# Token rows of the later pairs of jobs: an indirect transfer and transposes in place of products with the spread matrix

## What was changed

The tokens of the first pair are made as before. Then POOL adds `tok_hi` and `tok_lo` into float32 rows and stores them in a DRAM tensor `token_rows`. For each later pair the matmuls that make the slot weights carry one column more, the token's number; DVE turns it into an index, and POOL issues two indirect transfers of 128 rows each (4 KB a row) into `fetched`, which lies where `tok_hi` was. PE transposes these rows in four groups of four 128x128 blocks, ACT copies each group as the high part, and DVE subtracts to make the low part. The slot weights now come at the start of unit 11 and the groups at (unit, piece) (12, 0), (12, 2), (12, 4) and (13, 0). The loop over fetches on POOL is of fixed length, and a `memset` of the indices lets those of pairs that do not exist run in the last pair.

```diff
@@ -55,6 +55,8 @@
 PROLOGUE = 3
 MAX_JOBS = EXPERTS + 4
 LOGITS_BANK, COUNTS_BANK = 6, 7
+FIRST_WEIGHTS = 8
+FETCHED = {(12, 0): 0, (12, 2): 1, (12, 4): 2, (13, 0): 3}
 FILLERS = 16
 BIAS_W = 384
 WARM = 20
@@ -263,9 +265,9 @@
     return u // JOB_UNITS
-PAIR_GROUPS = 27
+PAIR_GROUPS = 24
 FIRST_GROUPS = 9
-PREP, EVEN, GATHER, SLOT_W, ODD, ODD_TAIL = 0, 2, 10, 18, 19, 10
+PREP, EVEN, SLOT_W, GATHER, ODD, ODD_TAIL = 0, 2, 10, 12, 16, 10
 MIXER_SUMS = 2 * DT
...
@@ -373,7 +376,9 @@
         job_sum = sb("job_sum", [P, 4, 4])
         job_place = sb("job_place", [P, 3, MAX_JOBS])
         job_weight = sb("job_weight", [P, 3, MAX_JOBS])
-        slot_w = sb("slot_w", [P, 6])
+        slot_w = sb("slot_w", [P, 9])
+        token_id = sb("token_id", [P, 4])
+        slot_token = sb("slot_token", [P, 2], mybir.dt.uint32)
         def over(name, at, words, end, dt=f32r):
@@ -397,6 +402,9 @@
         tok_hi_flat, at = over("tok_hi", rows_at, 3 * D, rows_end)
         tok_lo_flat, at = over("tok_lo", at, 3 * D, rows_end)
         tok_hi, tok_lo = (t[:, :].rearrange("p (n d) -> p n d", n=3) for t in (tok_hi_flat, tok_lo_flat))
+        fetched = [over(f"fetched{i}", rows_at + 4 * D * i, D, rows_end, f32)[0] for i in range(2)]
+        tok_sum_flat, at = over("tok_sum", rows_at + 12 * D, 3 * D, rows_end, f32)
+        tok_sum = tok_sum_flat[:, :].rearrange("p (n d) -> p n d", n=3)
         spread_flat, at = over("spread", q_at, 3 * 2 * SLOT, q_end)
         spread = spread_flat[:, :].rearrange("p (n i c) -> p n i c", n=3, i=2)
         turned_flat, at = over("turned", at, 2 * TOK, q_end)
...
@@ -795,6 +811,21 @@
                 if l == 0:
                     layer_inputs(1)
                     bias_tiles(1)
+            pool.wait_ge(he_ready, DT)
+            nc.gpsimd.tensor_tensor(tok_sum[:, 0:2, :], tok_hi[:, 0:2, :].bitcast(f32), tok_lo[:, 0:2, :].bitcast(f32), ALU.add)
+            nc.gpsimd.tensor_tensor(tok_sum[0:DEC, 2, :], tok_hi[0:DEC, 2, :].bitcast(f32), tok_lo[0:DEC, 2, :].bitcast(f32), ALU.add
+                                    ).then_inc(rows_summed_up, 1)
+            pool.wait_ge(rows_summed_up, 1)
+            for n, (t0, rows) in enumerate(TILES):
+                pool.dma_start(token_rows[t0:t0 + rows, :], tok_sum[0:rows, n, :]).then_inc(rows_kept, 16)
+            pool.wait_ge(rows_kept, 48)
+            for p in range(MAX_JOBS // 2 - 1):
+                pool.wait_ge(slot_token_ready, p + 1)
+                if p:
+                    pool.wait_ge(rows_fetched, 32 * p)
+                for i in range(2):
+                    nc.gpsimd.indirect_dma_start(fetched[i][:, :], None, token_rows[:, :],
+                                                 bass.IndirectOffsetOnAxis(ap=slot_token[:, i:i + 1], axis=0)).then_inc(rows_fetched, 16)
             pool.wait_ge(y_out, DT)
             pool.dma_start(y_t.rearrange("(k p) t -> p k t", p=P), h[:, :, :]).then_inc(out_done, 16)
...
@@ -1054,6 +1085,13 @@
                     he = (he_hi, he_lo)[k // 2]
                     nc.scalar.activation(he[:, :, 2, :], he[:, :, 1, :], ACT.Copy).then_inc(he_moved, 1)
+            def fetched_high(p, g):
+
+                act.wait_ge(misc_full, p * PAIR_GROUPS + (FIRST_GROUPS + GATHER + g + 1))
+                i, half = g // 2, g % 2
+                nc.scalar.activation(he_hi[:, 4 * half:4 * half + 4, i, :],
+                                     misc_bank(GATHER + g).rearrange("p (k c) -> p k c", k=4), ACT.Copy).then_inc(he_high, 1)
+
             def unit(p, u, gathers=True):
                 for k in range(PIECES):
@@ -1062,9 +1100,9 @@
                     if (u, k) != (1, 0):
                         round_piece(p, piece_no(u, k))
                     after_piece(p, u, k)
-                    if gathers and (u == 11 and k >= 3 or u == 12 and k < 5):
-                        i = k - 3 if u == 11 else k + 3
-                        gathered(p, FIRST_GROUPS + GATHER + i, i)
+                    at = PIECES * u + k - 3
+                    if gathers and (at // PIECES, at % PIECES) in FETCHED:
+                        fetched_high(p, FETCHED[at // PIECES, at % PIECES])
                     if k == 3 and u:
                         hidden_rounded(p, u - 1)
                         if u in (8, 15):
...
@@ -1443,11 +1482,27 @@
             def wide(a):
                 return rs[:, a, :].rearrange("p (n o) -> p n o", o=1).broadcast_to([P, 3, EXPERTS])
-            def slot_weights(p, group):
+            def slot_weights(p, group, i):
                 dve.wait_ge(misc_full, p * PAIR_GROUPS + (group + 1))
-                nc.vector.tensor_reduce(slot_w[:, 0:4], misc_bank(group)[:, 0:8].rearrange("p (i c) -> p i c", i=4), AX.X, ALU.add
-                                        ).then_inc(slot_w_ready, 1)
+                c = slice(6 * i, 6 * i + 6) if group == FIRST_WEIGHTS else slice(0, 6)
+                ins = nc.vector.tensor_reduce(slot_w[:, 3 * i:3 * i + 3], misc_bank(group)[:, c].rearrange("p (a c) -> p a c", a=3),
+                                              AX.X, ALU.add)
+                if i:
+                    ins.then_inc(slot_w_ready, 1)
+
+            def slot_tokens(p):
+
+                dve.wait_ge(slot_w_ready, p * 2 + 3)
+                tokens = slot_w[:, 0:6].rearrange("p (i c) -> p i c", i=2)[:, :, 2]
+                nc.vector.tensor_copy(slot_token[:, :], tokens).then_inc(slot_token_ready, 1)
+
+            def fetched_low(p, g):
+
+                dve.wait_ge(he_high, p * 4 + (g + 1))
+                i, half = g // 2, g % 2
+                nc.vector.tensor_tensor(he_lo[:, 4 * half:4 * half + 4, i, :], misc_bank(GATHER + g).rearrange("p (k c) -> p k c", k=4),
+                                        he_hi[:, 4 * half:4 * half + 4, i, :].bitcast(f32), ALU.subtract).then_inc(he_ready, 1)
             def hidden(p, u):
...
@@ -1569,13 +1624,17 @@
             root2 = rs[:, 9, :].rearrange("p (n o) -> p n o", o=1).broadcast_to([P, 3, 2])
             done(nc.vector.tensor_copy(weight_now[:, :, :, 0], weight[:, :, 0:2]))
             done(nc.vector.tensor_copy(weight_now[:, :, :, 2], root2))
+            dve.wait_ge(ids_made, 1)
+            done(nc.vector.tensor_copy(weight_now[:, :, :, 4], token_id[:, 0:3].rearrange("p (n o) -> p n o", o=1).broadcast_to([P, 3, 2])))
+            done(nc.vector.memset(weight_now[:, :, :, 5].bitcast(f32), 0.0))
             settle()
             done(nc.vector.tensor_tensor(weight_now[:, :, :, 3], root2, weight_now[:, :, :, 2].bitcast(f32), ALU.subtract))
             nc.vector.tensor_tensor(weight_now[:, :, :, 1], weight[:, :, 0:2], weight_now[:, :, :, 0].bitcast(f32), ALU.subtract
                                     ).then_inc(spread_ready, 1)
             low_piece(0, 2)
-            slot_weights(0, SLOT_W - GATHER)
+            for i in range(2):
+                slot_weights(0, FIRST_WEIGHTS, i)
             low_piece(0, 3)
             done(nc.vector.tensor_copy(ident_r[:, :], ident[:, :]))
             done(nc.vector.tensor_scalar(rt[:, TILES_OVER, 0], pc[:, 24:32], float(SLOT), None, ALU.is_gt))
...
@@ -1657,8 +1716,13 @@
                             add_tile(p, first + 7, 7)
                 if u == 10 and k == 3 and not tail:
                     next_spread(p)
-                if u == 12 and k == 4 and not tail:
-                    slot_weights(p, FIRST_GROUPS + SLOT_W)
+                if u == 11 and k == 3 and not tail:
+                    for i in range(2):
+                        slot_weights(p, FIRST_GROUPS + SLOT_W + i, i)
+                    slot_tokens(p)
+                at = PIECES * u + k - 3
+                if not tail and (at // PIECES, at % PIECES) in FETCHED:
+                    fetched_low(p, FETCHED[at // PIECES, at % PIECES])
             def unit(p, u, tail=False):
@@ -1693,6 +1757,7 @@
             with dve.Fori(0, last_pair) as p:
                 for u in range(PROLOGUE, PROLOGUE + PAIR_UNITS):
                     unit(p, u)
+            nc.vector.memset(slot_token[:, :], 0).then_inc(slot_token_ready, MAX_JOBS // 2 - EXPERTS // 2)
             for u in range(PROLOGUE, PAIR_UNITS):
                 unit(last_pair, u, tail=True)
             low_piece(last_pair, piece_no(PAIR_UNITS, 0))
@@ -2000,12 +2065,20 @@
                                                spread[:, n, :, :].rearrange("p i c -> p (i c)"), start=(n == 0), stop=(n == 2))
                 give_misc(ins)
-            def slot_weights(group):
-
-                for i in range(2):
-                    for n in range(3):
-                        ins = nc.tensor.matmul(misc_bank(group)[:, 4 * i:4 * i + 4], spread[:, n, i, :], weight_now[:, n, i, :],
-                                               start=(n == 0), stop=(n == 2))
+            def slot_weights(group, i, c0=0):
+
+                for n in range(3):
+                    ins = nc.tensor.matmul(misc_bank(group)[:, c0:c0 + 6], spread[:, n, i, :], weight_now[:, n, i, :],
```

(61 more changed lines are left out.)

## The computation

```python
def moe(h, w_router, b_router, w1, w3, w2):
    logits = jnp.einsum('...d,de->...e', h, w_router).astype(jnp.float32) + b_router.astype(jnp.float32)
    top_v, top_i = lax.top_k(logits, TOP_K)              # TOP_K = 2
    top_w = jax.nn.softmax(top_v, axis=-1)
    combine = jnp.einsum('...k,...ke->...e', top_w, jax.nn.one_hot(top_i, N_EXPERTS, dtype=jnp.float32))
    y = None
    for e in range(N_EXPERTS):                           # N_EXPERTS = 8
        term = combine[..., e:e + 1].astype(h.dtype) * swiglu(h, w1[e], w3[e], w2[e])
        y = term if y is None else y + term
    return y                                             # swiglu: (silu(h @ w1) * (h @ w3)) @ w2, inner width 3584
```

## Where the time went without the edit

| | |
|---|---|
| time, median of 3 runs | 1819.39 us (1819.09 to 1821.34) |
| the profiled execution's own time, its span | 1818.46 us, 1816.7 us |
| PE busy | 1780.1 us, 98% of the span |
| PE weight loads busy | 1588.1 us, 87% |
| DVE busy | 1415.2 us, 78% |
| ACT busy | 1099.0 us, 60% |
| POOL busy | 72.9 us, 4% |
| chain that ended last | "issue" 66%, PE 27%, DVE 3%, ACT 2%, POOL 1% |
| DMA moved | 487.06 MB, mean 268 GB/s |
| granted TensorE clock, whole span | 0.99 |
| window 1040 to 1290 us: PE, DVE, ACT busy | 250.00, 216.98, 183.36 us |
| same window: clock, DMA share, rate | 1.00, 0.97, 352 GB/s |

### Profiler output for the unedited kernel

One profiled execution on the slowest core, in us unless ns is written; L12 is line 12 of the kernel. 1 busy time (PEld: TensorE's weight loads), 2 busy tenths in 40 slices (PEclk: granted clock), 3 DMA queues, 4 the chain that ended last, 5 costly groups with the idle time before them and its releaser, 6 DMA issues.

```text
span 1816.7 us, 27550 instructions
## 1 busy us (share of the span) xinstructions
PE 1780.1 (98%) x10502; PEld 1588.1 (87%) x10502; DVE 1415.2 (78%) x1504; ACT 1099.0 (60%) x1068; POOL 72.9 (4%) x99
## 2 busy tenths in 40 slices
PE   9999999999999999999999999999999999999995
PEld 9899999999998999988888888888888888888884
DVE  6675667777765856779898889897888988988984
ACT  5455455333445344477777777777777777777772
POOL 2151000000000400000000000000000000000000
PEclk9999999999999999999999999999999999999998
DMA  9846545555443545469999999999999999999990
GB/s 342 278 145 216 167 151 166 172 162 163 163 161 123 161 140 165 162 206 378 372 361 344 337 341 368 372 348 322 362 341 382 363 340 338 354 362 367 352 353 27
DMA packets 253168, 487.06 MB, mean 268 GB/s; under 512 B 8160, under 2 KB 97280, under 8 KB 252784
## 3 DMA queue, kind: packets, MB, share of 16 engines
q1 hardware_dynamic: 248736, 467.87, 73.3%
q0 software_dynamic: 4304, 17.42, 2.7%
HBM read 477.38 MB, written 7.88 MB: 267 GB/s over the span
## 4 chain that ended last, share of the span: by engine, by line
issue 66%; PE 27%; DVE 3%; ACT 2%; POOL 1%; DMA 0%; SPq 0%; DVEq 0%; POOLq 0%
PE psum L1935 8%; PE psum L1937 8%; PE psum L1936 8%; POOL attn L789 1%; DVE w_lo L1150 1%; PE psum L1911 0%; PE psum L1910 0%; PE psum L1909 0%; ACT w_hi L821 0%; ACT attn L905 0%; DVE h_lo L1156 0%; DMA ring<-in_w_in 0%; PE psum L1814 0%; DVE attn L1262 0%; PE psum L1745 0%
## 5 line engine op out<-in xcount | busy, mean ns | idle before, releaser
L1438 DVE TENSOR_TENSOR e_lo<-ring,e_hi 128x2048 fp32r<-128x2048 f32 x224 | 511.7, 2290 | 76.8 <-ACT e_hi L1016 76.7
L1016 ACT ACTIVATE e_hi<-ring 128x2048 fp32r<-128x2048 f32 x224 | 429.8, 1919 | 162.6 <-PE psum L2049 162.6
L1150 DVE TENSOR_TENSOR w_lo<-ring,w_hi 128x1024 fp32r<-128x1024 f32 x218 | 267.2, 1231 | 165.0 <-ACT w_hi L821 163.3
L1935 PE MATMUL psum<-h_hi,w_hi 128*128 128x288 f32 x1248 | 373.4, 299 | 6.7 <-DVE w_lo L1150 3.4
L1936 PE MATMUL psum<-h_lo,w_hi 128*128 128x288 f32 x1248 | 369.9, 296 | 0.0
L1937 PE MATMUL psum<-h_hi,w_lo 128*128 128x288 f32 x1248 | 368.6, 295 | 0.0
L821 ACT ACTIVATE w_hi<-ring 128x1024 fp32r<-128x1024 f32 x218 | 229.9, 1057 | 212.2 <-PE psum L1937 191.6
L2047 PE MATMUL psum<-e_hi,he_hi 128*128 128x512 f32 x896 | 356.3, 398 | 0.2 <-ACT he_lo L1022 0.2
L2048 PE MATMUL psum<-e_lo,he_hi 128*128 128x512 f32 x896 | 351.7, 393 | 0.0
L2049 PE MATMUL psum<-e_hi,he_lo 128*128 128x512 f32 x896 | 351.7, 393 | 0.0
L1438 DVE TENSOR_TENSOR e_lo<-spare,e_hi 128x2048 fp32r<-128x2048 f32 x112 | 256.4, 2292 | 46.4 <-ACT e_hi L1016 46.0
(11 more groups left out here) (303 smaller groups left out, 1995.2 us busy)
## 6 DMA issues: line engine op xcount, KB each, us to landing
ring<-in_e_w SPq DMA_DIRECT2D x224, 1024.0 KB, 5.5
spare<-in_e_w SPq DMA_DIRECT2D x112, 1024.0 KB, 6.1
ring<-in_w_in SPq DMA_DIRECT2D x56, 1024.0 KB, 5.2
ring<-in_w SPq DMA_DIRECT2D x33, 1024.0 KB, 5.3
ring<-in_w_branch SPq DMA_DIRECT2D x12, 1024.0 KB, 5.1
ring<-in_w_out SPq DMA_DIRECT2D x8, 1024.0 KB, 5.3
bias_ext<-attn POOLq DMA_DIRECT2D x2, 2048.0 KB, 9.7
bias<-bias_ext POOLq DMA_DIRECT2D x2, 1536.0 KB, 12.3
```

The lines of the kernel that those rows point to most:

```text
L1016: nc.scalar.activation(e_hi[split_buffer(c)][:, :], expert_ring[s][:, 0:PIECE_W], ACT.Copy).then_inc(piece_rounded, 1)
L1150: nc.vector.tensor_tensor(low, src, high.bitcast(f32), ALU.subtract).then_inc(split, 1)
L1438: nc.vector.tensor_tensor(e_lo[buf][:, :], expert_ring[s][:, 0:PIECE_W], e_hi[buf][:, :].bitcast(f32), ALU.subtract).then_inc(piece_split, 1)
L1935: nc.tensor.matmul(bank(name), high, src[0][:, k, :], start=(k == 0), stop=False)
```

## Timing with the edit

The edit hardly moved the run time (-0.30%).

The kernel with the change takes 1813.65 us (median of 12 runs, 1811.17 to 1816.74); the kernel before takes 1819.45 us (12 runs, 1815.88 to 1821.78). The ratio is 0.9970, with a 95% interval of 0.9961 to 0.9979: faster by 5.8 us between the medians, where 11.4 were forecast. The profiled execution took 1814.30 us, with a span of 1812.6 us.

A forecast was written before the change was run, and what follows sets the result against it. PE was taken to bound the experts: 5.7 us removed less 1.5 added gains 4.2 us a pair, 12.6 in three, against about 0.5 us added once, with the fetch hidden. Forecast 1808 us, range 1804 to 1815.

The forecast's parts named there:

- PE sets the time in the stretch of the experts: Experts, window 1040 to 1290 us: PE always busy, ACT released by PE, never a transfer; PE time removed leaves the total.
- The forecast's condition, that nothing new has to be waited for: Experts: PE time taken out between two pieces comes off the total only if no new wait arises.
- Eight groups of gather matmuls cost 5.7 us a pair: PE, removed per pair: seven groups of six gather matmuls at 0.70 us and one at 0.79, 5.7 us.
- four groups of transposes cost 1.5 us: PE, added per pair: four groups of four 128x128 transposes at 0.35 us, 1.4 us, say 1.5.
- Added once, ahead of the first pair: a few small DVE operations on the routing path, about 0.5 us: Routing path before the first pair: a few small DVE operations add about 0.5 us once, by estimate.
- DVE has room for more: DVE, per pair: four added subtractions fit, since DVE is busy 216.98 of 250 us.
- The two indirect transfers of a pair take 8 to 12 us and just fit: Fetch from piece (11, 0) to first transposes: 1 MB with 256 descriptors takes 8 to 12 us, within about 13.9.
- The strongest way to the other side: Fetch: rows land about 20 us after indices, PE stands 6 us a pair, 1825 us; slower by over 0.2%: 0.06.

## Looking back

### Why the prediction was wrong

**The main cause.** The change takes 5.8 us off, where 11.4 were forecast. It gains 11.8 us on PE and loses 4.1 of them at the start of the experts, because POOL's two additions that make the token rows hold up DVE just where PE waits for DVE. With the additions left out (the rows stored without their low part) the kernel took 1808.39 us, 10.7 us under the kernel before, where the change as made took 1813.65, 5.8 under. The trace shows the hold: beside POOL's addition of 128x2048 (4.60 us) and the second one (4.44 us), a DVE subtraction took 6.71 us instead of 2.28 and a cast 2.42 instead of 0.22; without the additions both lengths came back, and of the 4.07 us lost 0.07 were left.

Step by step:

- PE sets the time in the stretch of the experts, so what leaves PE leaves the total: right. Over the three fetches and between them the kernel after gained 11.76 us on the kernel before. The forecast's condition, that nothing new has to be waited for, did not hold at the start of the experts: there PE waited 3.53 us in three waits for DVE that the kernel before does not have.
- Eight groups of gather matmuls cost 5.7 us a pair: right; four groups of transposes cost 1.5 us: too low. The forecast read 0.35 us a group from the transposes of the hidden block. The group itself holds PE 0.36 us, but it also lengthens a neighbour by 0.08: the next matmul holds PE 0.31 us instead of 0.23, and where the group stands behind the turning of a hidden block, which has that price anyhow, the turning takes 0.43 us instead of 0.35 (1497.07 to 1497.50). At 0.36 + 0.08 a group the four are 1.8 us, and 5.7 - 1.8 = 3.9; measured 3.86 or 3.87 a pair where 4.2 was forecast. With what lies between the fetches the gain is 11.8 us and not 12.6.
- "Added once, ahead of the first pair: a few small DVE operations on the routing path, about 0.5 us": this is the step that failed, the term of the sum for what the change adds once. The operations themselves were cheap: without POOL's additions the start of the experts took only 0.07 us longer than in the kernel before. What the sum left out is the two POOL additions. They stand in the diff, and the forecast counted only what was added to PE, DVE's own instructions and the DMA. They cost 4.07 us. (The sum itself gives 1819.4 - 12.6 + 0.5 = 1807.3 us; the 1808 that was forecast has 0.7 us on top for which it names no term.)
- DVE has room for more: right on average (it was busy 216.98 of 250 us in a window) and for the four subtractions a pair. It is not right at the start, where DVE comes out of the routing behind PE. The room there was 2.52 us of idle time, against a hold of 6.63 us.
- The two indirect transfers of a pair take 8 to 12 us and just fit: right. At the third pair of transfers the rows landed at 1495.8 us, 11.4 us after the first was issued, and PE turned them at 1497.50, about 1.7 us of margin; PE was not seen to wait for them at any of the three.
- The strongest way to the other side, rows that land 20 us after the indices and PE standing 6 us a pair for them, did not come.

What the numbers add up to, in the two profiled executions: 2.0 us of difference ahead of the experts, where the traces differ by up to 1.8 us with the same code, 4.1 lost at the start, 11.8 gained, and 1.5 lost in the tail, 4.2 under (4.1 by the spans). Of the tail, 1.2 us are steady: from POOL's issue of the output's store to the end of the span it is 9.43 us in the kernel before, 10.63 in the kernel after and 10.65 without the additions. The store's transfers end about as long after their issue in all (5.1 and 5.2 us to landing), so the 1.2 us lie after it. The forecast had no term for them, and which part of the change brings them was not tried and stays open. With them, 11.8 - 4.1 - 1.2 = 6.5 us against the measured 5.8, within the interval of the ratio (3.8 to 7.1 us).

**The mechanism.** With a third POOL addition of 128x2048 put behind the two, a DVE addition of 128x8 took 3.43 us instead of 0.16 and ended within 0.1 us of POOL's, while a memset, and a DVE operation that reads PSUM and began 0.01 us behind POOL's, took their usual time beside it. In the other direction POOL's addition of 32x1024 took 4.44 us, against 4.60 for one of twice the length: it began while DVE was in a subtraction that had 2.2 us to go, and 2.2 us and half of 4.60 make 4.5. So one engine's operation stands while the other's runs, and behind a wait the two take turns. The Trainium skill, "SBUF — State Buffer", section "Who interferes with whom", states that DVE and GpSimd share one pair of SBUF ports under an exclusive lock that makes the other wait in full, that a DVE instruction with two SBUF inputs contends with a GpSimd instruction that reads SBUF, that a cast can contend in a two-port mode, and that an instruction with at most one SBUF input outside such a mode does not contend. By that rule the trace agrees: the subtraction and the addition (6.71 and 3.43 us) and the cast (2.42 us) were held, the PSUM reader and the memset (0.15 and 0.06 us) were not. In which mode the cast ran, no row shows. The Trainium skill, "GPSIMD Engine Reference", section "3.1 Elementwise — side-by-side cycle accounting", gives 4497 ns for GpSimd's float32 addition of 2048 elements. Here the addition of 128x2048 took 4.60 us. The third one, whose two inputs were the same tile, took 3.61 us; why it was shorter was not tried.

**What a hold costs depends on where it stands.** With the same two additions moved into unit 5 of the first pair, DVE stood about as long (4.1 and 2.2 us) but PE lost 1.81 us instead of 4.07, and the kernel took 1811.0 us. What PE did not lose was taken up by DVE's idle time between pieces, 4.6 us in the 27 us ahead of the hold and none in the 24 us behind it, while PE worked on pieces that lay split. How much each of the two gave was not measured apart.

### What to carry to other kernels

Count every instruction that a change adds on any engine, and for GpSimd ask what DVE does at that moment: an addition on "idle" GpSimd (4% busy) was DVE time here, because DVE was at work on two SBUF operands. The share of busy time says how much room an engine has on average; the cost of a one-off is read at the place where it runs, from the idle time and the work done ahead there. When an expected gain comes out smaller, milestones that repeat once a unit, compared between two traces, show in one table where it was won and where it was given back.

### What the runs showed of the hardware

- A hold between DVE and POOL was whole and not proportional, in both directions: a DVE addition of 0.16 us became 3.43 us, and POOL's addition of 32x1024 took 4.44 us behind a DVE subtraction that had 2.2 us to go. A DVE cast with one SBUF input (float32 to the rounded format) was held too, 2.42 us instead of 0.22.
- An indirect transfer of 128 rows of 4 KB beside the weight stream landed 6.7 to 10.3 us after its issue in the kernel after. Around the third pair of them (1480 to 1500 us) the core's DMA engines moved 385 GB/s, against 335 in the same window of the kernel before, and a 1 MB transfer of the stream into its ring landed after 8.9 us instead of 6.1, with no wait on ACT for it.
